# Attention projections of two layers in quarters of 256 columns, with the attention steps spread over them

## The diff under test

In layers 0 and 1 the projections are cut in quarters of 256 columns, and one unit holds all eight blocks of 128 rows of a quarter (the first two quarters of q stay one half in two units, as before). The order is q 0 and 1, k 0, v 0, k 1, v 1, q 2, k 2, v 2, q 3, k 3, v 3. The nine quarters from v 0 on make 18 slots of half a unit; steps 0 to 7 stand in slots 0 to 7, steps 8 to 11 in slots 10 to 13, steps 12 and 13 in slots 16 and 17, steps 14 to 18 behind them. A value product now has 256 columns where it had 512. The first turns of the heads move to slot 15, their norms to slots 13 and 14, and the first output units to behind steps 14 and 16. Each quarter is copied out by itself, and the banks rotate by four.

```diff
--- before.py
+++ after.py
+        def add_quarter(w, n0):
+            units.append([(0, 256, w.rearrange("(k p) n -> p k n", p=P)[:, :, n0:n0 + 256])])
...
+        PARTS = [("q", 0), ("k", 0), ("v", 0), ("k", 1), ("v", 1), ("q", 2), ("k", 2), ("v", 2), ("q", 3), ("k", 3), ("v", 3)]
...
-            for c in range(2):
-                for part in range(3):
-                    first["qkv", l, c, part] = len(units)
-                    add_cols(wqkv, part * D + c * 512)
+            for part, c in PARTS:
+                first[part, l, c] = len(units)
+                if (part, c) == ("q", 0):
+                    add_cols(wqkv, 0)
+                else:
+                    add_quarter(wqkv, "qkv".index(part) * D + c * 256)
...
         SLOTS = 12
+        STEPS = [[s] for s in range(8)] + [[], [], [8], [9], [10], [11], [], [], [12], [13]]
+        TAIL = 14
+
+        def part_of_slot(slot):
+            return PARTS[2 + slot // 2]
+
+        def part_bank(part, c):
+            return bank[(PARTS.index((part, c)) + 1) % 4]
...
                 def q_out(c):
+                    last = first["q", l, c] + (1 if c == 0 else 0)
                     if l == 0:
-                        used(act, first["qkv", l, c, 0] + 1)
+                        used(act, last)
+                        for i in range(2 if c == 0 else 1):
+                            src = bank[i] if c == 0 else part_bank("q", c)
+                            ins = nc.scalar.activation(q_t[:, 2 * c + 2 * i:2 * c + 2 * i + 2, :],
+                                                       src[:, :].rearrange("p (g s) -> p g s", g=2), ACT.Copy,
+                                                       scale=HEAD_SCALE)
                     else:
                         wait(act, q_scaled, l, c)
+                        for m in range(2 * c, 2 * c + (4 if c == 0 else 2)):
+                            ins = nc.scalar.activation(q_t[:, m, :], q_t[:, m, :], ACT.Identity, scale=HEAD_SCALE,
+                                                       bias=bias_q8[:, m:m + 1])
                     ins.then_inc(q_ready.sem, 1)
 
+                u = first["q", l, 0]
                 split_to(u + 2 + 3)
...
-                for slot in range(SLOTS):
-                    if slot % 2 == 0:
-                        split_to(u + 6 + slot // 2 + 4)
-                    if slot == 3:
-                        q_out(1)
-                    if slot >= 1:
-                        attention_step(l, slot - 1)
-                for s in range(SLOTS - 1, 19):
+                for slot, steps in enumerate(STEPS):
+                    part, c = part_of_slot(slot)
+                    split_to(first[part, l, c] + 4)
+                    for s in steps:
+                        attention_step(l, s)
+                    if slot % 2 == 1 and part == "q":
+                        q_out(c)
+                for s in range(TAIL, 19):
                     attention_step(l, s)
+                    if s == 14:
+                        turns_hi(f"att{l}", 0)
                     if s == 16:
                         split_to(first["wo", l] + 4)
-                    if s == (13 if l == 0 else 12):
-                        turns_hi(f"att{l}", 0)
                 if l == 1:
                     split_to(first["wo", l] + 1 + 4)
                 turns_hi(f"att{l}", 1)
...
-                            wait(pe, q_ready, l, s // 8)
-                            wait(pe, k_ready, l, s // 8)
+                        if s % 4 == 0:
+                            wait(pe, q_ready, l, s // 4 if s >= 8 else 0)
+                            wait(pe, k_ready, l, s // 4)
...
-                    if i in (0, 8) and l < 2:
-                        wait(pe, v_ready, l, i // 8)
+                    if i % 4 == 0 and l < 2:
+                        wait(pe, v_ready, l, i // 4)
...
-                def qkv_units(c):
-                    for part in range(3):
-                        i = 3 * c + part
-                        if i >= 2:
-                            wait(pe, (q_ready, k_ready, v_ready)[(i - 2) % 3], l, (i - 2) // 3)
-                        u = first["qkv", l, c, part]
-                        b0 = 2 * (i % 2)
-                        for kh in range(2):
-                            if i == 0 and kh == 0:
-                                first_unit(features_unit(u, 0, pair(b0), True, x_cols, mix, fine=True), mix, (1, 2))
-                            elif part < 2:
-                                yield from features_unit(u + kh, kh, pair(b0), True, x_cols, mix)
+                def quarter(part, c):
+
+                    u = first[part, l, c]
+                    dst = part_bank(part, c)
+                    at = PARTS.index((part, c))
+                    if at >= 3:
+                        before, bc = PARTS[max(at - 4, 0)]
+                        wait(pe, {"q": q_ready, "k": k_ready, "v": v_ready}[before], l, bc)
+                    w_hi, w_lo = (w.rearrange("p (k n) -> p k n", k=KD) for w in unit(u))
+                    for i in range(2):
+                        half = slice(S * i, S * i + S)
+                        for k in range(KD):
+                            if part == "v":
+                                need(mix, i, k // 4)
+                                ins = three(dst[:, half], x_of(k, tok(i)), (w_hi[:, k, :], w_lo[:, k, :]),
+                                            i == 0 and k == 0, k == KD - 1)
                             else:
-                                yield from tokens_unit(u + kh, kh, (bank[b0], bank[b0 + 1]), mix, 0, 1)
-                        if l == 0 and i == 0:
-                            meta_turn()
-                        if l == 1 and i == 0:
-                            spread_root(mix, bank[4])
-
-                run(qkv_units(0))
+                                ins = three(dst[:, half], (w_hi[:, k, i * P:(i + 1) * P], w_lo[:, k, i * P:(i + 1) * P]),
+                                            x_of(k, x_cols), i == 0 and k == 0, k == KD - 1)
+                        if i == 1:
+                            ins.then_inc(s_used, 1)
+                        yield
+
+                u = first["q", l, 0]
+                first_unit(features_unit(u, 0, pair(0), True, x_cols, mix, fine=True), mix, (1, 2))
+                run(features_unit(u + 1, 1, pair(0), True, x_cols, mix))
+                if l == 0:
+                    meta_turn()
+                else:
+                    spread_root(mix, bank[4])
+                run(quarter("k", 0))
...
-                for slot, _ in enumerate(qkv_units(1)):
-                    if slot == 2:
-                        wait(pe, emb_lo, l)
-                    if slot >= 1:
-                        attention_step(l, slot - 1)
-
...
+                def quarters():
+                    for part, c in PARTS[2:]:
+                        yield from quarter(part, c)
+
+                for slot, _ in enumerate(quarters()):
+                    if slot == 2:
+                        wait(pe, emb_lo, l)
+                    for s in STEPS[slot]:
+                        attention_step(l, s)
+                    if slot == 15:
+                        wait(pe, q_ready, l, 3)
+                        head_turns(0)
+
+                def wo_units(kh):
+                    for n in range(2):
+                        yield from tokens_unit(first["wo", l] + 2 * kh + n, kh, (bank[n], bank[2 + n]), f"att{l}", 0, 1,
+                                               signal=summed.sem)
+
                 wo_first = wo_units(0)
-                for s in range(SLOTS - 1, 19):
+                wait(pe, k_ready, l, 3)
+                wait(pe, v_ready, l, 3)
+                for s in range(TAIL, 19):
                     attention_step(l, s)
-                    if s == (13 if l == 0 else 12):
-                        head_turns(0)
-                    if s in (15, 17):
+                    if s in (14, 16):
                         next(wo_first)
                 run(wo_first)
...
                 def k_out(c):
-                    used(dve, first["qkv", l, c, 1] + 1)
-                    if l == 1:
-                        link(over_rms(k_t, c, 1))
-                    for m in range(4):
-                        src = bank[2 * ((3 * c + 1) % 2) + m // 2][:, 256 * (m % 2):256 * (m % 2) + 256]
-                        if l == 0:
-                            ins = nc.vector.tensor_copy(k_t[:, 4 * c + m, :], src)
-                        else:
-                            src = k_t[:, 4 * c + m, :]
-                            ins = nc.vector.tensor_scalar(k_t[:, 4 * c + m, :], src, bias_q[:, 8 + 4 * c + m:9 + 4 * c + m],
-                                                          None, ALU.add)
+                    used(dve, first["k", l, c])
+                    src = part_bank("k", c)
+                    if l == 0:
+                        ins = nc.vector.tensor_copy(k_t[:, 2 * c:2 * c + 2, :], src[:, :].rearrange("p (g s) -> p g s", g=2))
```

(113 more changed lines are left out.)

## What the kernel has to compute

```python
qkv = h @ w_qkv                      # 256 x 1024 by 1024 x 3072
q, k, v = jnp.split(qkv, 3, axis=-1)
...                                  # 8 heads; two maps (m) per head
s = jnp.einsum('mbhqd,mbhkd->mbhqk', qblk, k).astype(jnp.float32) * scale + bias
a = jax.nn.softmax(s, axis=-1)
a = a[0] - lam * a[1]
return jnp.einsum('bhqk,bhkd->bhqd', a.astype(v.dtype), v)
...
o = rmsnorm(o, subln, eps=SUBLN_EPS) * (1.0 - lam_init)
return o.reshape(B, S, D_MODEL) @ w_o
```

## Baseline

| what | value |
|---|---|
| time, median of 3 runs | 1088.87 us |
| the profiled execution's own time | 1089.34 us |
| its span in the trace | 1087.6 us |
| TensorE (PE) busy | 1031.4 us, 95% |
| VectorE (DVE) busy | 649.4 us, 60% |
| ScalarE (ACT) busy | 490.1 us, 45% |
| first layer, 90 to 120 us: PE, DVE, ACT busy, granted clock | 26.49, 20.47, 15.63 us, 0.94 |
| first layer, 120 to 150 us: the same | 24.31, 19.23, 13.73 us, 0.83 |
| second layer, 440 to 470 us: the same | 27.81, 15.72, 14.85 us, 1.00 |
| second layer, 470 to 500 us: the same | 26.99, 12.16, 16.80 us, 1.00 |

### Profiler output for the unedited kernel

How to read it: one execution, slowest core, us unless ns; L and a number is a source line. 1 busy time by engine, 2 the same in 40 slices (tenths; PEclk the granted TensorE clock), 3 DMA queues, 4 the chain that set the end, 5 groups by cost and what they waited for, 6 DMA issues and landing times.

```text
span 1087.6 us, 13490 instructions
## 1 busy us (share of the span) xinstructions
PE 1031.4 (95%) x5372; PEld 862.4 (79%) x5372; DVE 649.4 (60%) x991; ACT 490.1 (45%) x719; POOL 114.5 (11%) x192
## 2 busy tenths in 40 slices
PE   1999799999999999989999999999999999999996
PEld 1987578888888898868888888888887788888885
DVE  4756767565556676544755555678733667545553
ACT  3545545444443654454544444365243335444441
POOL 4000099640000000000000000000202000000000
PEclk9999899999999999999999999999999599999998
DMA  9563147956555456223465555543643125665510
GB/s 275 203 223 114 43 115 176 272 191 192 193 193 178 151 195 220 90 78 116 151 220 191 193 194 193 177 152 112 240 149 101 39 78 187 200 193 168 185 73 39
DMA packets 102429, 175.53 MB, mean 161 GB/s; under 512 B 5856, under 2 KB 52960, under 8 KB 102368
## 3 DMA queue, kind: packets, MB, share of 16 engines
q1 hardware_dynamic: 95936, 165.69, 46.7%
q0 software_dynamic: 6224, 8.34, 2.9%
q10 hardware_dynamic: 208, 0.66, 0.2%
HBM read 173.61 MB, written 1.05 MB: 161 GB/s over the span
## 4 chain that ended last, share of the span: by engine, by line
PE 84%; DVE 7%; ACT 4%; issue 2%; DMA 2%; SPq 0%; DVEq 0%; ACTq 0%
PE bank L799 25%; PE bank L801 25%; PE bank L800 25%; ACT wh L513 2%; DVE wl L1193 2%; PE bank L814 2%; DMA raw<-in_da_w_qkv_dram 2%; PE bank L965 2%; PE bank L902 1%; ACT prob L569 1%; DVE prob L1310 1%; PE bank L900 1%; PE bank L944 1%; PE bank L919 1%; PE bank L891 1%
## 5 line engine op out<-in xcount | busy, mean ns | idle before, releaser
L1193 DVE TENSOR_TENSOR wl<-raw,wh 128x2048 fp32r<-128x2048 f32 x156 | 358.7, 2308 | 233.4 <-ACT wh L513 233.1
L513 ACT ACTIVATE wh<-raw 128x2048 fp32r<-128x2048 f32 x156 | 295.6, 1911 | 133.9 <-PE bank L801 124.7
L799 PE MATMUL bank<-wh,xh 128*128 128x512 f32 x728 | 290.9, 400 | 1.5 <-DVE xl L1272 1.5
L800 PE MATMUL bank<-wl,xh 128*128 128x512 f32 x728 | 285.6, 392 | 0.0
L801 PE MATMUL bank<-wh,xl 128*128 128x512 f32 x728 | 285.5, 392 | 0.0
L801 PEld LDWEIGHTS bank<-wh,xl 128*128 128x128 f32 x728 | 137.8, 189 | 29.4
L799 PEld LDWEIGHTS bank<-wh,xh 128*128 128x128 f32 x728 | 138.0, 190 | 29.0 <-issue 1.9
L800 PEld LDWEIGHTS bank<-wl,xh 128*128 128x128 f32 x728 | 138.2, 190 | 27.1
L799 PE MATMUL bank<-xh,wh 128*128 128x256 f32 (+1 forms) x416 | 123.0, 296 | 10.2 <-DVE xl L1272 9.9
L799 PE MATMUL bank<-wh,ah 128*128 128x512 f32 x320 | 127.4, 398 | 0.0
L801 PE MATMUL bank<-wh,al 128*128 128x512 f32 x320 | 125.1, 391 | 0.0
(11 more groups left out here) (210 smaller groups left out, 889.8 us busy)
## 6 DMA issues: line engine op xcount, KB each, us to landing
raw<-in_w_ff_dram SPq DMA_DIRECT2D x32, 1024.0 KB, 5.2
raw<-in_ffn_w_gate_dram SPq DMA_DIRECT2D x44, 512.0 KB, 4.0
raw<-in_ffn_w_up_dram SPq DMA_DIRECT2D x44, 512.0 KB, 5.0
raw<-in_ffn_w_down_dram SPq DMA_DIRECT2D x22, 1024.0 KB, 5.0
raw<-in_da_w_qkv_dram SPq DMA_DIRECT2D x12, 1024.0 KB, 7.2
raw<-in_na_w_qkv_dram SPq DMA_DIRECT2D x12, 1024.0 KB, 5.1
raw<-in_w_in_dram SPq DMA_DIRECT2D x12, 1024.0 KB, 5.1
raw<-in_ple_w_gate_dram SPq DMA_DIRECT2D x8, 1024.0 KB, 5.1
```

Of the source, the lines that this page charges most:

```text
L513: nc.scalar.activation(wh[:, i % RING, :], raw[:, i % RAW, :], ACT.Copy).then_inc(s_hi, 1)
L799: nc.tensor.matmul(dst, lh, rh, start=start, stop=False, skip_group_check=True)
L800: nc.tensor.matmul(dst, lh, rl, start=False, stop=False, skip_group_check=True)
L1193: nc.vector.tensor_tensor(wl[:, i % RING, :], raw[:, i % RAW, :], wh[:, i % RING, :].bitcast(F32), ALU.subtract).then_inc(s_lo, 1)
```

## A guess before measuring

TensorE was taken to bound both stages, with only its waits for VectorE and ScalarE to win. A first-layer gain of 2 to 6 us and about 1 in the second summed to about 5 us: 1084 us, range 1076 to 1091.

## On the chip

Slower: a run takes 0.89% more time than it did.

The changed kernel takes 1098.95 us (median of 4 runs, 1098.32 to 1099.75) beside 1088.93 us of the kernel before in the same rounds: a ratio of 1.0089, with a 95% interval of 1.0072 to 1.0107. It is 10.0 us slower. 1084 us was predicted, with a range of 1076 to 1091 us.

The account below looks back on a forecast made before the run.

Parts of the forecast that it names:

- Eight bare steps become five: End of the first layer's attention: fewer steps without projection work, cutting into some 14 us of waiting and half clock.
- the 14 us of waiting in the first layer: First layer, bare steps 11 to 18: 35.8 us long, about 22 us TensorE's own work, the rest waiting and half clock.
- the last v 2 us: End of the first layer: the values' last copy stands before step 14, a new wait of about 2 us.
- the first output block 5 us: End of the first layer: the block waits for turns that ScalarE reaches late, about 5 us.
- the last steps 3 us: End of the first layer: steps 16 to 18 still wait, about 3 us.
- The sum of the first layer, 2 to 6 us gained: First layer as a whole: less waiting in the bare steps, net of new waits and narrower matmuls, gains 2 to 6 us.
- 10 that stay: End of the first layer: about 10 of the 14 us are left after the change's own waits.
- may stall a little more: First layer's slots: the 18 slots may stall a little more than the 12 did; no size given.
- VectorE fills 61 of the 72 us of the slots: First layer's 18 slots: VectorE's load, about 61 of 72 us, given as the reason for possible extra stalls.
- The second layer wins about 1 us: Second layer: of 7 us waiting, shorter copies after each quarter win perhaps 2, less 1 for narrower matmuls.
- The narrower value matmuls cost about 1 us a layer: Value projection: two 256-column matmuls at 0.12 us replace one of 512 at 0.23, 96 times a layer, about 1 us.
- The other side, 1092 us: First layer: slots stall 6 us more on VectorE, first output block waits 7 us; slower by over 0.2% had chance 0.17.

## Looking back

### Why the prediction was wrong

Slots are the half units of the projections between which attention steps stand; bare steps stand behind them, with no projection to fill their waits; turns are the transposes of the finished heads, kept as a high part that ScalarE makes and a low part that VectorE makes.

The main cause of the measured outcome: in both layers the first block of the output projection was put behind step 14, where it has to wait for the low part of the first turns, and ScalarE makes their high part only after its whole share of step 14. TensorE waits 4.52 us in the first layer and 2.15 us in the second, and runs at half clock behind it; in the second layer that half clock is new (0.91 granted from 480 to 500 us, where it was 1.00), in the first the kernel before had it at the end of its bare steps too (0.64 from 126 to 140 us, now 0.63). With the turns made ahead of step 14, and nothing else altered, the kernel is 1.4 us over the kernel before in place of 10.0; with the output blocks one step later, 1.7 us over. Either way over 8 of the 10 us go.

The second cause: the first scores now follow the matmuls of the first k, which they need, within half a unit, and VectorE split a weight unit before it copied that k out. TensorE waits 2.1 and 3.1 us for it. With k copied first 3.6 us go; 3.3 us of waiting came back one step later, where the scores wait for VectorE's share of the first step. With the output blocks one step later and k copied first the kernel takes 1086.54 us, 1.5 us under the kernel before (ratio 0.9981, 0.9971 to 0.9990).

Where the forecast failed: it had 4 us gained in the first layer and 1 in the second, and the trace has 2.6 us lost in the first, 6.2 in the second and 1.1 in the rest. Two steps of it failed. In the first layer, off by 6.6 us, it put the new stalls of the slots at nothing, where the trace has about 5.7 us. In the second, off by 7.2 us, it carried none of the new waits over, where the trace has 5.2 us of waiting and half clock behind it.

Point by point, as the prediction had it:

- *Eight bare steps become five, and part of the 14 us of waiting in the first layer goes.* Right in kind: the bare part fell from 35.8 to 29.3 us.
- *The change makes waits of its own at the end of the first layer: the last v 2 us, the first output block 5 us, the last steps 3 us.* Right in kind, and the first two nearly to size: 1.76 and 4.52 us; the third came out at half, 1.55 us. The wait that turned out to be the main cause was named and priced in this layer, and still the sum came out on the side of a gain.
- *The sum of the first layer, 2 to 6 us gained.* This step failed, first by its own terms: 14 us of waiting less 10 that stay, less 1 for the narrower matmuls leaves 3 us, before any stall in the slots; the middle of 4 that was given is not that sum. Then "may stall a little more" had no price, and the trace has 2.15 us for the first k, 2.2 us for the normed heads before the turns in slot 15 (1.86 and 0.33) and about 1.4 us of half clock behind that (not all of this is new: the granted clock from 90 to 120 us is 0.94 in both kernels). The layer lost 2.6 us.
- *VectorE fills 61 of the 72 us of the slots, so they may stall a little more.* A load was reckoned, not an order. VectorE was busy 54.8 of the 77.6 us from 46.8 to 124.4 us, and the long waits that the runs moved came from one instruction standing behind another that could have waited. Only at the start of the slots had VectorE no gap (in the run with k copied first it works from 46.1 to 54.6 us without one), which fits that the wait for k came back in part.
- *The second layer wins about 1 us.* This is the largest miss: it lost 6.2 us. The new waits were worked out for the first layer and not carried to the second, though most of its code is the same. There the two at the ends of the slots are 3.06 us (first k) and 2.15 us (first output block) and the half clock behind them an estimated 3.1 us; with 1.2 us for the narrower values, by their pace, that is 9.5 us lost, so that some 3 us were won by the rest of the change, by difference.
- *The narrower value matmuls cost about 1 us a layer.* Near the 1.2 us that the pace of the matmuls gives (96 at 0.227 us a layer became 192 at 0.12). The quarters alone, with the steps in their old places, took 2.2 us more than the kernel before, but no run shows that this is their price and not the clock's.
- *The other side, 1092 us, by stalls in the slots and a wait of 7 us before the first output block.* The right place, but too small, since it had nothing for the second layer and nothing for the clock.

The Trainium skill, TensorE: Matmul & The Clock Gate, section Architectural detail, says that ScalarE and VectorE take their instructions strictly first in, first out. The trace agrees: the turn's high part, whose input TensorE had made by 116 us, ran at 132.36 us behind squares that nobody waited for yet, and with the order altered in the program the 4.52 us were gone.

What stays open: why the rest of the program, which has no altered line, was about 1.1 us longer, and what the 2.2 us of the quarters alone consist of; the stretches at half clock differ in place from run to run, and no run here separates them.

### What to carry to other kernels

When a stage is cut finer so that its consumer starts earlier, look at both ends of it, the first consumer step and the first step of the next stage: the slack that hid the order of each helper engine's program is gone there, and the copy that now gates TensorE has to be put ahead of weight splits, squares and exponentials that can wait. Price every wait in every layer that shares the code, and allow for half clock behind each wait of some microseconds: in the second layer here it was estimated at 1.6 us behind a wait of 3.06 us and again behind one of 2.15 us. A gain that is made of many short waits can be lost to a few long ones.

### What the runs showed of the hardware that was not expected

The half clock behind a wait does not go by the wait's length alone. In the changed kernel the first layer's wait of 2.15 us for k was followed by matmuls at full pace (0.12 us; granted clock 1.00 from 45 to 66 us). In the run with the turns made ahead of step 14, which has the same program at this place, the same wait of 2.16 us was followed by some 3 us at half pace (0.92 granted), and so was a wait of 1.82 us near it in the run with k copied first (0.92). What decides it is not shown. The pace has two values for each width, 0.12 and 0.21 us for 256 columns, 0.23 and 0.43 us for 512, and nothing between for longer than one or two matmuls. The Trainium skill, TensorE: Matmul & The Clock Gate, section What's actually happening, states two states of 1.2 and 2.4 GHz; the trace agrees that there are two, but the slow pace is 1.8 to 1.9 times the fast one and not twice. So a wait of two or three microseconds can cost itself and half as much again, as the 3.06 us for the first k of the second layer did (an estimated 1.6 us more).
